# RG-LRU rounds with the GLU gate ahead of the roots, modulation tiles split between attention and rounds, first loads ordered by halves of the tokens

**Profiler page.** The page is one execution under the profiler, slowest core; times in us unless marked ns, Lnnn a source line. Parts: engine busy times, 40 slices in busy tenths (PEclk is TensorE's granted clock), DMA queues, the critical chain, the costliest instruction groups (busy, mean ns, idle before and its releaser), DMA issues.

```text
span 1392.7 us, 18859 instructions; the slowest of 8 cores (1374.9 to 1392.7 us)
## 1 busy us (share of the span) xinstructions
PE 1206.4 (87%) x6468; PEld 545.7 (39%) x6578; DVE 814.7 (58%) x1139; ACT 709.4 (51%) x856; POOL 215.9 (16%) x247
## 2 busy tenths in 40 slices
PE   4298867799999799999997887769999889999994
PEld 3143333233444244444443333324444334444443
DVE  2074776754344787774168477675444488886144
ACT  2327786542224666443262778665342676544253
POOL 1330010001010023332005001010000003333000
PEclk9599997787899899999999999789999989999997
DMA  9989823225877336452057961421436505652002
GB/s 210 159 117 142 114 37 88 56 47 76 118 114 117 61 52 108 86 93 42 0 91 99 146 111 35 90 63 40 80 69 110 89 18 98 116 103 50 13 1 121
DMA packets 63437, 117.82 MB, mean 85 GB/s; under 512 B 11184, under 2 KB 46448, under 8 KB 59504
## 3 DMA queue, kind: packets, MB, share of 16 engines
q0 software_dynamic: 46480, 95.10, 43.6%
q1 hardware_dynamic: 16864, 21.50, 5.7%
HBM read 196.01 MB, written 6.32 MB: 145 GB/s over the span
## 4 chain that ended last, share of the span: by engine, by line
PE 70%; DVE 10%; issue 8%; ACT 7%; DMA 5%; DVEq 0%; POOL 0%; ACTq 0%; POOLq 0%
PE ps L141 69%; ACT sb_arena L147 5%; DVE sb_xT L150 3%; DMA sb_wsl<-w_mod 3%; DMA sb_wsl<-w_in_ext 2%; DVE sb_arena L150 2%; DVE sb_arena L162 1%; PE ps L144 1%; DVE sb_xT L156 1%; ACT L147 1%; DVE sb_confT L156 1%; DVE sb_arena L153 1%; DVE sb_arena L165 1%; ACT sb_confT L147 1%; ACT sb_hT L147 0%
## 5 line engine op out<-in xcount | busy, mean ns | idle before, releaser
L141 PE MATMUL ps<-sb_hT,sb_wsl 128*128 128x512 bf16 x2693 | 624.5, 390 | 35.8 <-DMA sb_wsl<-w_in_ext 15.1
L141 PEld LDWEIGHTS ps<-sb_hT,sb_wsl 128*128 128x128 bf16 x2752 | 274.0, 100 | 380.7 <-issue 102.2
L156 DVE SCALAR_TENSOR_TENSOR sb_arena<-ps,sb_vecs,sb_arena 128x1020 f32<-128x1020 f32 x176 | 220.0, 1273 | 47.7 <-ACT sb_arena L147 47.5
L147 ACT ACTIVATE sb_arena<-ps,sb_vecs 128x1024 f32<-128x1024 f32 x98 | 116.9, 1195 | 146.4 <-PE ps L141 63.9
L147 ACT ACTIVATE sb_arena<-ps,sb_hbm 128x512 f32<-128x512 f32 x96 | 65.7, 687 | 178.8 <-PE ps L141 149.3
L156 DVE SCALAR_TENSOR_TENSOR sb_arena<-sb_arena,ps 128x512 f32<-128x512 f32 x96 | 65.5, 684 | 134.8 <-PE ps L141 134.7
L141 PE MATMUL ps<-sb_arena 128*128 128x512 bf16 (+5 forms) x591 | 118.5, 336 | 23.6 <-ACT sb_arena L147 14.9
L147 ACT ACTIVATE sb_arena<-sb_xT 128x512 bf16<-128x512 f32 x128 | 73.0, 621 | 128.8 <-DVE sb_xT L156 122.3
L150 DVE TENSOR_TENSOR sb_arena<-sb_arena 128x512 f32<-128x512 f32 (+3 forms) x124 | 101.9, 830 | 57.6 <-ACT sb_arena L147 46.5
L174 POOL DMA_DIRECT2D sb_wsl<-wts x71 | 39.5, 556 | 562.9 <-PE ps L141 549.8
L147 ACT ACTIVATE sb_arena<-ps 128x512 f32<-128x512 f32 (+4 forms) x140 | 87.8, 647 | 65.9 <-PE ps L141 57.3
(11 more groups left out here) (110 smaller groups left out, 1242.6 us busy)
## 6 DMA issues: line engine op xcount, KB each, us to landing
sb_wsl<-wts POOLq DMA_DIRECT2D x30, 1024.0 KB, 10.3
sb_wsl<-w_mod POOLq DMA_DIRECT2D x24, 1024.0 KB, 12.6
sb_wsl<-wts POOLq DMA_DIRECT2D x16, 768.0 KB, 8.8
sb_upad<-sb_confT SPq DMA_DIRECT2D x128, 71.3 KB, 2.1
sb_wsl<-wts POOLq DMA_DIRECT2D x16, 384.0 KB, 5.5
sb_arena<-wts POOLq DMA_DIRECT2D x8, 704.0 KB, 13.6
sb_wsl<-wts POOLq DMA_DIRECT2D x8, 704.0 KB, 8.1
sb_arena<-x SPq DMA_DIRECT2D x8, 512.0 KB, 17.1
```

What stands on the lines that cost most here:

```text
L141: return Ins(self.e and self.e.matmul(out, lhsT, rhs, start=start, stop=stop))
L147: return Ins(self.e and self.e.activation(out=out, in_=in_, func=func, **kw))
L156: return Ins(self.e and self.e.scalar_tensor_tensor(out=out, in0=in0, scalar=scalar, in1=in1, op0=op0, op1=op1))
```

**Timings so far.**

- time, median of 3: 1387.89 us
- profiled execution: 1394.3 us, its slowest core's span 1392.7 us
- TensorE busy: 1206.4 us (87%)
- VectorE busy: 814.7 us (58%)
- ScalarE busy: 709.4 us (51%)
- chain that ended last: PE 70%, DVE 10%, issue 8%, ACT 7%, DMA 5%

**Computes.**

```python
mod = silu(c) @ w_mod + b_mod              # 6 parts of 1024: 12 tiles of 512 columns
h = x * (1 + scale1) + shift1              # parts 0, 1 (tiles 0-3)
q, k, v, xb, xc = split(h @ w_in)
# A: windowed attention over q, k, v with rotary on q and k
# B: RG-LRU, both directions d, on xb after a width-4 convolution
r = sigmoid(xb @ wa + ba); i = sigmoid(xb @ wx + bx)
log_a = -8 * softplus(-lam) * r
a = exp(log_a); b = sqrt(1 - exp(2 * log_a)) * (i * xb)
h_t = a_t * h_(t-1) + b_t                  # linear scan; the directions are added
# C: convolution module
a_, g = split(xc); u = a_ * sigmoid(g)     # the GLU
u = silu(layer_norm(depthwise_conv_31(u)))
# merge of A, B, C with gates sigmoid(h @ w_merge); x = LN(alpha * x + gate1 * y); FFN (parts 2-5)
```

**Modification.** The rounds' order changes on ScalarE (GLU gate before the square roots) and VectorE (GLU before the first scan, the previous chunk's convolution eviction between the scans). Modulation tiles 8 to 11 move from attention into the rounds, which then take three bank pairs in turn, since bank 7 stays held. The second half of x is loaded after the first projection tile has landed, and transposed within the input projection. Rotary tables and mask are loaded later.

```diff
-        names += [(("mod", l, j), 8, 512) for j in range(4, 12)]
-        names += [(("win", l, 3), 8, 512), (("win", l, 4), 8, 512)]
+        names += [(("mod", l, j), 8, 512) for j in range(4, 8)]
+        names += [((k, l, j), 8, 512) for k, j in (("win", 3), ("mod", 8), ("mod", 9), ("win", 4), ("mod", 10), ("mod", 11))]
...
-    def turn4(self):
-        b = self.i % 4
+    def turn3(self):
+        b = self.i % 3
...
-    XIN = [af32(i * 4096, [128, 1024]) for i in range(8)]
+    XIN = [af32(i * 4096, [128, 1024]) for i in range(4)]
+    for t_ in (attnT, lruT):
+        XIN += [t_[:, 2 * i:2 * i + 2, :].rearrange("p c t -> p (c t)").bitcast(F32) for i in range(2)]
...
+    def pe_xt(pe, tb):
+        for half in range(2):
+            pe.wait_ge(ld["ident"], 0)
+            pe.wait_ge(xin_in[tb], 0)
+            ps = pe_bank(pe, ("xt", tb, half), banks.turn8())
+            for q in range(4):
+                c = half * 4 + q
+                ins = pe.transpose(ps[:, q * 128:(q + 1) * 128], XIN[tb][:, c * 128:(c + 1) * 128], ident[:])
+            ins.then_inc(grp, ("xt", tb, half))
+
     def pe_attn_in(pe, l):
         for th in range(2):
             for cname in WIN_CHUNKS[:10]:
+                if l == 0 and th == 0 and cname == "xb2":
+                    for tb in range(4, 8):
+                        pe_xt(pe, tb)
                 pe_win(pe, l, cname, (th,), banks.turn8)
...
-                if ti % 2 == 1:
-                    pe_mod(pe, l, 4 + 2 * c + th, (ti // 2,))
+                if ti % 4 == 1 and ti < 8:
+                    pe_mod(pe, l, 4 + c, (2 * th + ti // 4,))
...
     def pe_pair(pe, group):
-        return pe_pair_at(pe, group, 2 * banks.turn4())
+        return pe_pair_at(pe, group, 2 * banks.turn3())
...
             if c > 0:
                 pe_conv(pe, l, c - 1)
+            pe_mod(pe, l, 8 + c)
...
     def act_attn_in(act, l, th):
...
+            if l == 0 and th == 0 and c == 2:
+                for tb in range(4, 8):
+                    act_xt(act, tb)
+                act_first_h(act, 1)
...
             act_decay(act, l, c)
+            act_glu_gate(act, l, c)
             act_root(act, l, c)
-            act_glu_gate(act, l, c)
...
             for th in range(2):
                 gi += 4 + len(band_tiles(th))
                 dve.wait_ge(pre_act, (l, "sink"))
-                if (c, th) == (3, 1):
-                    dve_mod_b(dve, l)
...
+            dve_glu(dve, l, c)
             dve_scan(dve, l, c, 0)
-            dve_glu(dve, l, c)
+            if c > 0:
+                dve_conv_out(dve, l, c - 1)
             dve_scan(dve, l, c, 1)
             dve_final(dve, l, c)
             dve.tensor_tensor(lruT[:, c, :], Ib[c % 2][0], Ib[c % 2][1], ALU.add).then_inc(lru_ok, (l, c))
-            if c > 0:
-                dve_conv_out(dve, l, c - 1)
+        dve_mod_b(dve, l)
...
         pool_weights(pool, NSLOT - 1)
+        pool_use(pool, ("mod", 0, 1))
         pool.dma_start(ropec[:], ropec_d).then_inc(ld["ropec"], 0)
         pool.dma_start(ropes[:], ropes_d).then_inc(ld["ropes"], 0)
+        for j in range(2, 4):
+            pool_use(pool, ("mod", 0, j))
         pool.dma_start(maskb[:], maskb_d).then_inc(ld["mask"], 0)
-        for j in range(4):
-            pool_use(pool, ("mod", 0, j))
...
         for tb in range(8):
+            if tb == 4:
+                first = wpos[("win", 0, 0)]
+                sp.wait_ge(w_in[first % NSLOT], first)
             sp.dma_start(XIN[tb], x_d[tb * 128:(tb + 1) * 128, :]).then_inc(xin_in[tb], 0)
```

More of the change, by code:

```diff
@@ L850, in pe_program @@
         banks.again()
[L851 to L859, removed]
+        for tb in range(4):
+            pe_xt(pe, tb)
         for l in range(DEPTH):
@@ L942, in act_prepare, with act_xt, act_first_h @@
             act.activation(derl[:, l, 0:8], derl[:, l, 8:16], AF.Ln).then_inc(pre_act, (l, "log"))
-    def act_first_h(act):
-        act.wait_ge(mod_ok, (0, "A"))
[L946 to L951, removed]
+    def act_xt(act, tb):
+        act.wait_ge(grp, ("xt", tb, 0))
+        act.activation(xT[:, 0:4, tb * 128:(tb + 1) * 128], PG(("xt", tb, 0)).rearrange("p (q t) -> p q t", q=4),
+                       AF.Copy).then_inc(by_act, ("xt", tb, 0))
+    def act_first_h(act, th):
+        act.wait_ge(mod_ok, (0, "A"))
+        act.wait_ge(by_dve, ("xt", 4 * th + 3, 1))
+        act.wait_ge(by_act, ("xt", 4 * th + 3, 0))
+        for c in range(8):
+            act.activation(hT[:, c, tsl(th)], xT[:, c, tsl(th)], AF.Identity, bias=modT[:, 0, c:c + 1],
+                           scale=der[:, c:c + 1]).then_inc(h_ok, (0, 0, c, th))
     def act_attn_in(act, l, th):
@@ L1127, in act_program @@
         act_prepare(act)
[L1128 to L1132, removed]
+        for tb in range(4):
+            act_xt(act, tb)
+        act_first_h(act, 0)
         for l in range(DEPTH):
@@ L1205, in dve_rope, with dve_xt @@
         dve.wait_ge(rot_ok, (l, name, th))
+    def dve_xt(dve, tb):
+        dve.wait_ge(grp, ("xt", tb, 1))
+        dve.tensor_copy(xT[:, 4:8, tb * 128:(tb + 1) * 128],
+                        PG(("xt", tb, 1)).rearrange("p (q t) -> p q t", q=4)).then_inc(by_dve, ("xt", tb, 1))
     def dve_attn(dve, l):
@@ L1211, in dve_attn @@
             for name in ("kA", "q0", "q1", "q2", "q3"):
+                if l == 0 and th == 0 and name == "q3":
+                    for tb in range(4, 6):
+                        dve_xt(dve, tb)
                 dve_rope(dve, l, name, th)
+            if l == 0 and th == 0:
+                for tb in range(6, 8):
+                    dve_xt(dve, tb)
         dve.wait_ge(ld["flag"], 0)
@@ L1499, in pool_lru @@
         pool_taps(pool, l, 1)
+        pool_use(pool, ("mod", l, 9))
+        pool_taps(pool, l, 2)
         pool_use(pool, ("win", l, 4))
-        pool_taps(pool, l, 2)
         pool_taps(pool, l, 3)
+        pool_use(pool, ("mod", l, 11))
     def pool_program(pool):
@@ L1545, in pool_program @@
                 ins.then_inc(vaug_ok, (l, th))
-            for j in range(5, 12):
+            for j in range(5, 8):
                 pool_use(pool, ("mod", l, j))
```

**Predicted.** Limits: transfers at the start, a nearly full TensorE in attention, the eviction-to-eviction loop in the rounds. 3 + 9 - 6 = 6 us a layer, 12 us in two, plus 2 us at the start: 1374 us, range 1355 to 1390.

**Outcome.** The edit cost 0.59% of the run time.

The changed kernel takes 1395.15 us (median of 9 runs) against 1387.89 us: a ratio of 1.0059, 95% interval 1.0048 to 1.0069, so 0.0059 x 1388 = 8.2 us slower. The forecast was 1374 us.

What follows compares the result with a forecast made beforehand.

Steps and rivals of the forecast that it cites:

- The start: Before attention, TensorE waits for transfers: first projection tile some 12 us earlier, third perhaps 8 us, counted as 2 us gained.
- The transposes: In the start, 32 transposes now stand behind the third projection tile, at about 0.24 us each.
- Attention: TensorE nearly full there; four of eight modulation tiles leave, with vector work of the last group: about 3 us a layer gained.
- Three rounds: Loop from convolution eviction to eviction shortens by moving eviction and GLU ahead: 3 us each, 9 us a layer gained.
- The last round and the merge: Late square roots and bank 7, held until the modulation's second part is done, cost about 6 us before the merge.
- The way named for a slower time: Three bank pairs stop TensorE running ahead; rounds gain nothing, the last loses 6 us a layer: 1394 us; no separate chance.

**Why the prediction was wrong.**

The main cause of the slower time is the start. Waiting with the second half of x put the last piece of h from 61 to 88 us, and GpSimd, which waits for that piece before its memsets, issued the load of the first modulation tile of attention at 103 us instead of 75. TensorE then stood 6.1 us (median of eight cores) for it before attention. With the old start put back, the changed kernel takes 1383.69 us and equals the kernel before (ratio 0.9998, against 1.0059); the new start alone costs 0.69%; and letting GpSimd go on after the first half of h takes 0.38 of the 0.59% away.

- **The start was forecast to gain 2 us, and costs 10.3** (end of the first attention output, median of eight cores). The forecast had the first projection tile land some 12 us earlier and the third 8 us earlier, and gave most of that back to 32 transposes, their copies and the second half of h. The first tile did come 12.1 us earlier. The third gained only 5.4; from 28 to 70 us the DMA share was 1.05 or more, so it had to be loaded beside the second half of x. The transposes were priced at 0.24 us each, 7.7 us in all, which leaves 0.3 of the 8 us, so the 2 us don't follow from the forecast's own terms; they took 5.6 us with a wait among them, and behind them TensorE waited five times 0.33 us for pieces of h. The projections end at a median of 104.0 us instead of 99.2. But the step that failed was to count TensorE's path alone. It left out who else waits for the last piece of h: GpSimd does, and it had the next load behind that wait. This is 6.4 of the 10.3 us, by the run in which GpSimd didn't wait for it (first attention output at 129.9 us instead of 136.3); the other 3.9 us are the late projections, which is argued from the trace and was not tried by itself.
- **Attention was forecast to gain 3 us a layer, and gained 1.4.** Only the size was off. Four modulation tiles of 0.99 us each left, 4.0 us of TensorE's work, but the stretch is not TensorE's alone: in core 5 its busy time there fell by 2.6 us (58.6 to 56.0), and its idle time grew by 1.1 (8.4 to 9.5).
- **Three rounds were forecast to gain 3 us each,** because VectorE's eviction of the convolution, for which TensorE waits, was moved ahead. The loop from eviction to eviction did fall, from 24.4 to 21.7 us in core 5, and round 2 gained 3.0 us, though not by that wait: it was 5.16 us there and is 5.11 now, while the wait for the GLU, 2.38 us, went. The 12.7 us in two waits that the forecast read came from a core at a lower granted clock (0.74 over the rounds, against 0.80 to 0.83 in six others). And the kernel before has no such loop in round 1, since the first eviction that TensorE waits for is in round 2: the row of that wait says two times, not three. Round 1 took 18.9 us there and takes 21.8 now (21.3 with the new order of the rounds alone), since its scans now wait for the gate's matmuls. So the step "3 us for each of three rounds" failed, and rounds 0 to 3 together gained 0.7 us in layer 0 (83.1 to 82.4).
- **The last round and the merge were forecast to lose 6 us, by late roots and a held bank.** That the new order costs in the last round was right, and about 5 us a layer; the bank hardly mattered. With the new order alone, four bank pairs and no held bank, TensorE waits 8.8 us before the merge all the same (4.7 before), for the last sum of the scans. With the old order in the last round alone the wait is 3.1 us and the kernel takes 1373.29 us, 0.82% less than before. So the new order is worth 5 to 6 us a layer in the first three rounds (rounds to the merge's first product 89.1 to 83.2 and 89.7 to 84.6 us), and in the last round it takes nearly all of that back (88.0 and 89.3 us): no later round waits there for what the order brings forward. That run put ScalarE's roots and VectorE's GLU and eviction back together, so it doesn't show what the late roots cost alone.
- **Moving four modulation tiles into the rounds,** with the three bank pairs and the held bank that go with it, costs there more than attention gains: with it and the old start the rounds to the merge's product take 90.5 and 91.5 us, without it 88.0 and 89.3, against 1.3 us gained in each attention. In the whole time it makes no difference that is clear of noise (ratios 0.9998 and 0.9997 to the kernel before).
- **The way named for a slower time** was three bank pairs that keep TensorE from running ahead, at 1394 us. The time came near that by luck, for another reason: the run with three pairs and the old start is no slower than the kernel before.

On the table load, which stands ahead of the roots and of each return to the gates: the Trainium skill, page "ScalarE: Activation LUTs", section "What ACT_TABLE_LOAD costs", gives about 1283 ns for the load and a drain of about 1380 ns beside it. The trace agrees on the load, 1.28 us in each row of the last round, and shows no such drain: the load at 260.24 us is followed by the roots at 261.53, 1.29 us after its start.

**What to carry to other kernels.**

When an input is delayed, list every engine that waits for its last piece, and read what stands behind that wait in each queue: a load behind it is delayed too, even if its slot has been free for long. When a step is moved ahead in a loop, ask of each iteration what it releases; here the first had nothing to wait for and the last released nothing, and there the old order can be kept. The "times" of a wait's row tells how many iterations it closes. Read such a row in several cores with their granted clock beside it: the eviction's 12.7 us were of a core at 0.74, where six others had 10.3 to 11.2.

**What was not expected of the hardware.**

The transfer engines were almost idle while TensorE's next weights were still in memory. In these windows of the changed kernel (length, then busy us and count of TensorE, its weight loads, VectorE, ScalarE and GpSimd, then granted clock, DMA share, GB/s) the share is 0.08 and 0.28. The 1 MB of the first modulation tile were issued only at 103 us and took 13.3 us to land:

```profile
74.00:88.00 14.00, 10.80 (x62) 6.14 (x59) 5.18 (x9) 8.57 (x14) 0.00 (x0) 1.00 0.08 16
88.00:104.00 16.00, 15.70 (x73) 7.22 (x74) 13.08 (x25) 4.00 (x8) 15.72 (x33) 1.00 0.28 43
```

So there was room for that load, and its slot was free, but the room came when GpSimd, still at its wait for h or at the work behind it, did not issue it.
